# The V rows of five of nine expert tiles are read as one whole table and multiplied with weight matrices made from one-hot rows

**Profile.** The page is one execution under the profiler, slowest core; times in us unless marked ns, Lnnn a source line. Parts: engine busy times, 40 slices in busy tenths (PEclk is TensorE's granted clock), DMA queues, the critical chain, the costliest instruction groups (busy, mean ns, idle before and its releaser), DMA issues.

```text
span 4610.3 us, 46291 instructions
## 1 busy us (share of the span) xinstructions
PE 3486.6 (76%) x16122; PEld 1731.9 (38%) x16122; DVE 2734.5 (59%) x6463; ACT 911.3 (20%) x1858; POOL 2441.7 (53%) x2375
## 2 busy tenths in 40 slices
PE   7989999989899898978898988998443344433456
PEld 4656755655356443544443554434100000000011
DVE  3443412788876768775568757777843565575410
ACT  3552310134423100133444222001000000000000
POOL 0000000275777565567776766655666666666665
PEclk9999999999999899999999988998655555555567
DMA  7774452799999999999998999999999899999998
GB/s 305 285 263 191 163 164 82 277 328 329 347 377 374 384 419 400 407 351 378 391 387 321 375 358 406 407 403 393 374 378 379 336 372 377 374 370 352 375 372 316
DMA packets 422693, 1572.17 MB, mean 341 GB/s; under 512 B 47720, under 2 KB 63464, under 8 KB 411328
## 3 DMA queue, kind: packets, MB, share of 16 engines
q0 software_dynamic: 340384, 1289.90, 72.2%
q1 hardware_dynamic: 78448, 271.38, 15.8%
q10 hardware_dynamic: 3632, 7.94, 0.5%
HBM read 1526.42 MB, written 42.61 MB: 340 GB/s over the span
## 4 chain that ended last, share of the span: by engine, by line
PE 42%; DVE 18%; POOL 11%; another core or an unknown queue 10%; issue 9%; DMA 8%; ACT 1%; ACTq 0%; DVEq 0%; SPq 0%; POOLq 0%
PE bank L2606 7%; DVE peer_u_ring L2712 6%; PE wide L1891 6%; DMA peer_v_ring<-in_peer_v,expertsT 5%; POOL peer_u_ring L2539 4%; PE wide L1460 4%; PE wide L808 4%; POOL peer_v_ring L2549 4%; PE wide L2233 4%; PE wide L1448 3%; PE wide L871 2%; POOL w_ring L2549 2%; DMA peer_u_ring<-in_peer_u,experts 2%; PE wide L881 2%
## 5 line engine op out<-in xcount | busy, mean ns | idle before, releaser
L2539 POOL DMA_INDIRECT peer_u_ring<-in_peer_u,experts x1098 | 1153.2, 1050 | 603.0 <-issue 299.5
L2549 POOL DMA_INDIRECT peer_v_ring<-in_peer_v,expertsT x840 | 881.9, 1050 | 515.1 <-PE bank L2606 222.6
L2712 DVE SCALAR_TENSOR_TENSOR peer_u_ring<-peer_u_ring,wide 128x1024 f32<-128x1024 f32 x654 | 781.7, 1217 | 408.0 <-DMA peer_u_ring<-in_peer_u,experts 325.8
L2606 PE MATMUL bank<-peer_v_ring,peer_lone 128*32 128x512 f32 x3360 | 607.6, 730 | 450.3 <-DMA peer_v_ring<-in_peer_v,expertsT 280.9
L2606 PE MATMUL bank<-w_ring,peer_lone 128*32 128x512 f32 x1056 | 303.5, 962 | 345.7 <-DMA w_ring<-in_peer_v,expertsT 199.5
L2712 DVE SCALAR_TENSOR_TENSOR peer_u_ring<-peer_u_ring,peer_h 128x1024 f32<-128x1024 f32 x444 | 532.4, 1219 | 15.0 <-DMA peer_u_ring<-in_peer_u,experts 9.9
L2606 PEld LDWEIGHTS bank<-peer_v_ring,peer_lone 128*32 128x32 f32 x3360 | 92.8, 117 | 791.3 <-issue 771.9
L2549 POOL DMA_INDIRECT w_ring<-in_peer_v,expertsT x264 | 252.3, 956 | 141.2 <-issue 74.6
L808 PE MATMUL wide<-hT,w_ring 128*128 128x384 f32 x768 | 271.5, 501 | 6.9 <-ACT hT L589 3.6
L2606 PEld LDWEIGHTS bank<-w_ring,peer_lone 128*32 128x32 f32 x1056 | 50.5, 140 | 582.0 <-issue 576.6
L1460 PE MATMUL wide<-w_ring,hT 128*128 128x256 f32 x1152 | 260.4, 383 | 0.2 <-issue 0.2
(11 more groups left out here) (332 smaller groups left out, 5204.5 us busy)
## 6 DMA issues: line engine op xcount, KB each, us to landing
w_ring<-in_weights SPq DMA_DIRECT2D x312, 512.0 KB
sb_kc<-in_kcT POOLq DMA_DIRECT2D x16, 2048.0 KB, 7.7
sb_vc<-in_vc POOLq DMA_DIRECT2D x16, 2048.0 KB, 8.6
peer_u_ring<-in_peer_u,experts POOLq DMA_INDIRECT x1098
mod_w<-in_w_ada SPq DMA_DIRECT2D x15, 1024.0 KB, 10.8
peer_v_ring<-in_peer_v,expertsT POOLq DMA_INDIRECT x840
mod_w_later<-in_w_ada SPq DMA_DIRECT2D x9, 1024.0 KB, 7.0
scores<-sel_sc SPq DMA_DIRECT2D x6, 1024.0 KB
```

The costliest lines, as they stand in the source:

```text
L2539: pool.indirect_dma_start(buffer, None, K.A["peer_u"], bass.IndirectOffsetOnAxis(ap=K.ids_of[:, j % CHOSEN, k:k + 1], axis=0)).then_inc(lo ...
L2549: pool.indirect_dma_start(buffer, None, K.A["peer_v"], bass.IndirectOffsetOnAxis(ap=K.ids_of_turned[:, j % CHOSEN, t:t + 1], axis=0)).then ...
L2606: last = pe.matmul(self.F.psum[strip:strip + 32, :], self.lone[:, mark - at:mark - at + 32], self.buffer("v", m)[0][:, c * HALF:(c + 1) * ...
L2712: dve.scalar_tensor_tensor(u, u, 1.0, h2, ALU.mult, ALU.mult, accum_out=self.dots[:, j % 2, k:k + 1]).then_inc(self.dot_done, 1)
```

**Timings so far.**

- time, median of 3: 4450.35 us (4444.53 to 4457.32)
- span of the profiled execution: 4610.3 us
- bytes moved, mean rate: 1572.17 MB, 341 GB/s
- gathers (queue 0): 1289.90 MB, 72.2% of 16 engines' span
- busy: PE, DVE, POOL, ACT: 3486.6, 2734.5, 2441.7, 911.3 us

**Task.**

```python
def peer_block(h, peer_wq, peer_keys, peer_u, peer_v):
    '''h: (n, D). Product-key retrieval over N_KEYS^2 single-neuron experts, PEER_HEADS heads.'''
    n = h.shape[0]
    q = (h @ peer_wq).reshape(n, PEER_HEADS, 2, PEER_HALF)
    s = jnp.einsum('nhpd,hpkd->nhpk', q, peer_keys).astype(jnp.float32)
    sc, ix = lax.top_k(s, PEER_TOPK)
    cand = (sc[:, :, 0, :, None] + sc[:, :, 1, None, :]).reshape(n, PEER_HEADS, PEER_TOPK * PEER_TOPK)
    cid = (ix[:, :, 0, :, None] * N_KEYS + ix[:, :, 1, None, :]).reshape(n, PEER_HEADS, PEER_TOPK * PEER_TOPK)
    top, pos = lax.top_k(cand, PEER_TOPK)
    eid = jnp.take_along_axis(cid, pos, axis=-1)
    g = jax.nn.softmax(top, axis=-1)
    act = jax.nn.gelu(jnp.einsum('nhkd,nd->nhk', peer_u[eid], h).astype(jnp.float32))
    w = (g * act).astype(h.dtype)
    return jnp.einsum('nhk,nhkd->nd', w, peer_v[eid])
```

**Modification.** For tiles 3, 4, 5 (set 0) and 6, 7 (set 1) no V rows are gathered. Their experts' numbers and weights are kept. After the last stage, between slots 778 and 1060 for set 0 and 1062 and 1262 for set 1, a dense product takes their place. An expert's number is 128 i + j. For half of the j at a time, and eight tokens of a tile at a time (a "build" unit), VectorE makes for each of a token's 128 experts a one-hot row over the 64 j times its weight; ScalarE (with Abs and Relu) and VectorE make one-hot rows over the 128 i; one TensorE matmul per token multiplies the two, and ScalarE copies the eight results from PSUM bank 6 into a weight matrix in SBUF. Then, for each j (a "chunk" unit), 128 rows of the V table (0.52 MB) come in by a plain DMA through 4 buffers and are multiplied with the weights of all tiles of the set, two matmuls of 512 columns for each tile, summed in PSUM over all 128 j. The units are laid over the slots by two estimates, BUILD and CHUNK. The U rows of tiles 6, 7, 8 and the V rows of tile 8 are still gathered in the same slots. The gathers' extra 8 buffers become 4, used by tile 8 alone; ids and gates are kept for 2 tiles instead of 4; the dot product after slot 754 reads h from SBUF instead of a copy in PSUM.

```diff
-CHOSEN = 4
+CHOSEN, NAMED = 4, 2
 CHOICE_PIECES = 4
+K_MORE = 4
+DENSE = ((3, 4, 5), (6, 7))
+DENSE_SLOTS = ((778, 1060), (1062, 1262))
+KEPT_WEIGHTS = 4
...
+LAST_STAGE_SLOT = SLOTS * GROUPS[-1].first - MARGIN
+DENSE_TILES = [j for tiles in DENSE for j in tiles]
+def is_summed(j):
+    return j not in DENSE_TILES
+def summed_before(j):
+    return sum(is_summed(t) for t in range(j))
...
+            users[NU + m % NV].append(("v", m))
+        for k in range(P):
+            at = k % (NU + K_MORE)
+            users[(at + self.TURN) % NU if at < NU else NV + at].append(("v", P * summed_before(TILES - 1) + k))
...
+        return s < LAST_STAGE_SLOT and not any(self.K.leave_banks(G) <= s < self.K.take_banks(G) for G in GROUPS[1:])
     def free_ids(self, dve, j):
-        if j >= CHOSEN:
-            dve.wait_ge(self.v_used, P // 2 * (j - CHOSEN + 1))
+        if j >= NAMED:
+            dve.wait_ge(self.dot_done, SLOTS * (j - NAMED + 1))
...
-            if 0 <= j < TILES:
+            if 0 <= j < TILES and is_summed(j):
...
+        first, rest = DENSE
+        self.dense.begin(sp)
+        self.dense.stream(sp, 0, P)
+        self.dense.stream(sp, P, P + self.dense.BUFFERS)
+        for j in first:
+            self.store_late(sp, j)
+            sp.wait_ge(self.late_out, 16 * (j - first[0] + 1))
+            self.load_late(sp, j + 1)
+        self.dense.used(sp, P - 1)
+        for j in range(rest[0] + 1, TILES):
+            self.load_late(sp, j)
+        self.dense.stream(sp, P + self.dense.BUFFERS, 2 * P)
+        for j in range(rest[0], TILES):
+            self.store_late(sp, j)
+        sp.wait_ge(self.late_out, 16 * (TILES - first[0]))
...
+            self.dense.tensor(pe, s)
...
+        if is_summed(j):
+            if j:
+                act.wait_ge(self.lone_ready, 8 * summed_before(j))
+            kept = self.wT[:, :]
+        else:
+            kept = self.dense.keep_weights(act, j)
...
+    HALVES, COLS, BATCH, FEW = 2, NKEYS // 2, 8, 4
+    A_RING, B_RING, BUFFERS = 3, 2, 4
+    BUILD, CHUNK = 3.4, 0.92
+    LEAD, END_STEP = 3, 8
...
+        self.ones = room.sb("dense_a", [P, self.A_RING, self.FEW, P])
+        self.cols = room.sb("dense_b", [P, self.B_RING, self.BATCH, self.COLS])
+        self.iota = room.sb("dense_iota", [P, P])
+        tall = max(len(tiles) for tiles in DENSE)
+        self.W = Arena(K.nc, (SBUF_TO - 4 * tall * self.COLS * P) // 32 * 32, SBUF_TO).sb("dense_w", [P, tall, self.COLS, P])
...
+        out = {}
+        for d, tiles in enumerate(DENSE):
+            units = []
+            for half in range(self.HALVES):
+                units += [("build", d, half, b, self.BUILD) for b in range(P // self.BATCH * len(tiles))]
+                units += [("chunk", d, half, c, self.CHUNK * len(tiles)) for c in range(self.COLS)]
+            lo, hi = DENSE_SLOTS[d]
+            total, done = sum(u[-1] for u in units), 0.0
+            for kind, d, half, n, cost in units:
+                out.setdefault(lo + int((hi - lo) * done / total), []).append((kind, d, half, n))
+                done += cost
+        return out
...
+        return n % 4 != 3 if n < 2 * self.HALVES * self.batches(0) else n % 2 == 0
...
+    def stream(self, sp, lo, hi):
+        by_second = self.K.A["peer_v"].rearrange("(i j) n -> j i n", j=NKEYS)
+        for n in range(lo, hi):
+            if n == 0:
+                sp.wait_ge(self.peer.v_used, P // 2 * summed_before(DENSE_TILES[0]))
+            if n >= self.BUFFERS:
+                self.used(sp, n - self.BUFFERS)
+            sp.dma_start(self.row_buffer(n), by_second[n % P]).then_inc(self.row_in[n % self.BUFFERS].sem, 16)
...
+    def build(self, pe, d, half, b):
+        K = self.K
+        bank = K.banks[6]
+        if d == 0 and half == 0 and b == 0:
+            pe.wait_ge(self.peer.dot_done, LAST_STAGE_SLOT)
+            bank.begin(pe, "dense_w", signals=False)
+        r = self.batch(d, half, b)
+        pe.wait_ge(*self.b_ready.at(r + 1))
+        if r:
+            pe.wait_ge(*self.w_kept.at(r))
+        for a in range(2):
+            n = self.few(d, half, b, a)
+            pe.wait_ge(*self.made(n))
+            for t in range(self.FEW):
+                at = self.COLS * (self.FEW * a + t)
+                last = pe.matmul(bank.psum[:, at:at + self.COLS], self.ones[:, n % self.A_RING, t, :], self.cols[:, r % self.B_RING, self.FEW * a + t, :], start=True, stop=True)
+            last.then_inc(self.w_full.sem, 1)
+    def add_chunk(self, pe, d, half, c):
+        j, tiles = self.COLS * half + c, range(len(DENSE[d]))
+        n = P * d + j
+        if j == 0:
+            pe.wait_ge(self.peer.dot_done, LAST_STAGE_SLOT)
+            for i in tiles:
+                for h in range(2):
+                    self.acc(i, h).begin(pe, ("acc", d, i, h))
+        if c == 0:
+            pe.wait_ge(*self.w_kept.at(self.batch(d, half, self.batches(d) - 1) + 1))
+        pe.wait_ge(*self.row_in[n % self.BUFFERS].at(16 * (n // self.BUFFERS + 1)))
+        for i in tiles:
+            for h in range(2):
+                last = pe.matmul(self.acc(i, h).psum, self.w_of(d, i)[:, c, :], self.row_buffer(n)[:, h * HALF:(h + 1) * HALF], start=(j == 0), stop=(j == P - 1))
+                if j == P - 1:
+                    last.then_inc(self.acc(i, h).full, 1)
+        if j < P - 1:
+            last.then_inc(self.chunk_used.sem, 1)
...
+    def scalar(self, act, s):
+        for kind, d, half, n in self.units.get(s + self.LEAD - 1, ()):
+            if kind == "build":
+                self.hot_rows(act, d, half, n)
+                if n:
+                    self.keep_built(act, d, half, n - 1)
+            elif n == 0:
+                self.keep_built(act, d, half, self.batches(d) - 1)
+        for d, tiles in enumerate(DENSE):
+            for i, j in enumerate(tiles):
+                if s == DENSE_SLOTS[d][1] + self.END_STEP * i:
+                    self.keep_sums(act, d, i, j)
+    def hot_rows(self, act, d, half, b):
+        i, at = self.place(d, b)
+        mine = [a for a in range(2) if self.by_act(self.few(d, half, b, a))]
+        if half == 0 and b == 0:
+            act.wait_ge(*self.key_steps.at(4 * (sum(len(t) for t in DENSE[:d + 1]))))
+            if d == 0:
+                act.wait_ge(*self.iota_in.at(16))
+        for a in mine:
+            n = self.few(d, half, b, a)
+            if n >= self.A_RING:
+                act.wait_ge(*self.w_full.at(n - self.A_RING + 1))
+            for t in range(self.FEW):
+                token = at + self.FEW * a + t
+                last = act.activation(self.ones[:, n % self.A_RING, t, :], self.iota[:, :], ACT.Abs, bias=self.first_key[:, i, token:token + 1], scale=-1.0)
+            last.then_inc(self.abs_done.sem, 1)
+        for a in mine:
+            n = self.few(d, half, b, a)
+            act.wait_ge(*self.abs_done.at(self.made_by_act(n)))
+            act.activation(self.ones[:, n % self.A_RING], self.ones[:, n % self.A_RING], ACT.Relu, bias=1.0, scale=-1.0).then_inc(self.a_by_act.sem, 1)
...
+        act.wait_ge(*self.w_full.at(self.few(d, half, b, 1) + 1))
+        built = self.K.banks[6].psum.rearrange("p (t j) -> p j t", t=self.BATCH)
+        act.activation(self.w_of(d, i)[:, :, at:at + self.BATCH], built, ACT.Copy).then_inc(self.w_kept.sem, 1)
...
+    def vector(self, dve, s):
+        for kind, d, half, n in self.units.get(s + self.LEAD, ()):
+            if kind == "build":
+                if half == 0 and n == 0:
+                    self.set_keys(dve, d)
+                self.hot_columns(dve, d, half, n)
...
+        out, tokens = self.cols[:, r % self.B_RING], slice(at, at + self.BATCH)
+        shape = [P, self.BATCH, self.COLS]
+        iota = self.iota[:, half * self.COLS:(half + 1) * self.COLS]
+        dve.tensor_tensor(out, iota.unsqueeze(1).broadcast_to(shape), self.second_key[:, i, tokens].unsqueeze(2).broadcast_to(shape), ALU.is_equal).then_inc(self.b_equal.sem, 1)
+        for a in range(2):
+            n = self.few(d, half, b, a)
+            if not self.by_act(n):
+                if n >= self.A_RING:
+                    dve.wait_ge(*self.w_full.at(n - self.A_RING + 1))
+                token, few = at + self.FEW * a, [P, self.FEW, P]
+                dve.tensor_tensor(self.ones[:, n % self.A_RING], self.iota[:, :].unsqueeze(1).broadcast_to(few),
+                                  self.first_key[:, i, token:token + self.FEW].unsqueeze(2).broadcast_to(few), ALU.is_equal).then_inc(self.a_by_dve.sem, 1)
+        weights = K.kept_wT[:, DENSE_TILES.index(j) % KEPT_WEIGHTS, tokens]
+        dve.wait_ge(*self.b_equal.at(r + 1))
+        dve.tensor_tensor(out, out, weights.unsqueeze(2).broadcast_to(shape), ALU.mult).then_inc(self.b_ready.sem, 1)
```

More of the change, by code:

```diff
@@ L2417 @@
 class Peer:
-    REFILL, MORE_FROM = 16, 5
+    REFILL = 16
     TURN = SLOTS % (NU + NV)
@@ L2765, in vector, with __init__, at, planned @@
                 next(pieces)
+            self.dense.vector(dve, s)
             yield
```

(159 more changed lines are left out.)

108 lines of the change are left out of this document (62 added, 46 removed).

**After the run.** Slower: a run takes 13.3% more time than it did.

The changed kernel takes 5049.01 us (median; 5032.63 to 5052.95) against 4450.89 us: ratio 1.1332, 95% interval 1.1311 to 1.1354, 598 us slower. It moves fewer bytes (1371.29 MB in place of 1572.17 MB) and TensorE is the engine that fills the time. The profiled execution of the kernel before that the rows were read from was 160 us longer than the kernel's time, so a second one is shown among the experiments, and what lies in which part is counted from that.

A forecast was written before the change was run, and what follows sets the result against it. TensorE with full DMA engines was taken to bound the kernel up to the last stage's end, the DMA engines after it. Savings of 120 and 20 us, together 140, gave 4310 us, between 4170 and 4440.

The forecast's parts named there:

- the price of a table product: After the last stage: matmuls of 0.46 us each, two to three tiles' pairs a piece, under the 2.8 us of its transfers.
- The transfers of the table: After the last stage: 256 table pieces, each 2.8 us for 1.0 MB of transfers at 375 GB/s, 707 us.
- The builds: After the last stage: one-hot work costs VectorE 3.6 us per batch of eight tokens, times 160 is 576 us.
- The rival that was named: After the last stage: batches without overlap at low clock, 5 us, chunks at half clock; 250 us more, 4530 us; slower 0.16.
- The first part: 2400 to 3230 us, to the last stage's end: 246 V gathers and 72 us of matmuls go; 710 us, 120 less.
- the last part: 3230 to 4610 us, after the last stage: about 1360 us against 1380, 20 less.
- head and tail: After the last stage: 75 us beside the one-hot work and the table pieces.

**Why the prediction was wrong.**

Forecast were 4310 us, 140 us faster; measured were 5049 us, 598 us slower. The main cause is the time of the f32 products of the table against the weight matrices on TensorE: they fill four stretches of 1140 us together, in which TensorE is busy without a gap (1,280 products of 0.865 us are 1107 of it, the rest are V sums of tile 8). With one bf16 product in the place of each and all else unchanged the kernel took 4560 us, 489 us less. With half of the f32 products left out it took 4571 us. The products that build the matrices are the second cause: with those alone in bf16 it took 4894 us, 155 us less. With both in bf16 it took 4414 us, 0.8% faster than the kernel before.

**The step that failed: the price of a table product.** The forecast put a product of 512 columns at 0.46 us, the busy time of a group over its count. A piece of the table (128 of its rows, times the weights of three or two tiles, two products for each tile) then needs at most 2.8 us of TensorE, and the pieces were held to be bound by transfers, 2.8 us each, 707 us in all (256 times 2.8 is 717; the slip changes nothing). But an f32 matmul stands in the trace as two records; the count was of records. In the changed kernel a product takes 0.865 us (332.00 us for 384), a piece for three tiles 5.2 us, and the four table stretches 1140 us. The check was at hand before the run: 9 tiles of 64 token pairs call four matmuls a pair, 2,304 calls, and the kernel before has 4,608 records of them (3,360 + 1,056 + 192):

```profile
L2606 PE MATMUL bank<-peer_v_ring,peer_lone 128*32 128x512 f32 x3360 | 607.6, 730 | 450.3 <-DMA peer_v_ring<-in_peer_v,expertsT 280.9
L2606 PE MATMUL bank<-w_ring,peer_lone 128*32 128x512 f32 x1056 | 303.5, 962 | 345.7 <-DMA w_ring<-in_peer_v,expertsT 199.5
...
L2606 PE MATMUL bank<-peer_u_ring,peer_lone 128*32 128x512 f32 x192 | 46.9, 730 | 20.9 <-issue 15.3 <-DMA peer_u_ring<-in_peer_v,expertsT 5.1
```

The Trainium skill, FP8 and Floating Point Precision, section TensorE Precision Notes, says that true f32 makes four passes through the array, and the Trainium skill, TensorE: Matmul & The Clock Gate, section Back-to-back issue gap, gives N / 2.4 + 2.5 ns for an isolated matmul, 216 ns at 512 columns. Four of these are an estimate of 0.863 us from these two pages of the Trainium skill, with which the measured 0.865 us agrees; one bf16 product took 0.23 us. The same section of the Trainium skill gives about 131 ns at 512 columns for matmuls in a stream with their weight loads, which four times over would be an estimate of 0.52 us; the products here are such a stream, and the measurement does not agree with that figure.

**The transfers of the table** were sized about rightly for a kernel that is bound by them: forecast 707 us at 375 GB/s, measured 637 us with bf16 products and 655 us with half of the f32 ones left out, at 380 to 412 GB/s. It is what the change would have got had TensorE been out of the way.

**The builds** (one-hot rows and the small products that make the weight matrices of them, eight tokens a batch, 160 batches) were put at 3.6 us a batch, 576 us; they took 705 us, 4.4 us a batch. The forecast counted VectorE alone. In three of the four build stretches the granted clock stood at 0.50 or 0.51, the lower level, and eight products with their weight loads took 3.65 us of a batch of 4.6 us in the first of them. With bf16 products, and nothing else changed in the builds, they took 560 us, so TensorE had set the pace, and VectorE was busy 149 of the first 150.5 us: the forecast's term, once TensorE is taken out. The one build stretch at a clock of 0.98, which also had fewer instructions of VectorE beside it (92 in place of 259), took 2.95 us a batch.

**The rival that was named** (slow batches at the low clock, table products at half the clock, 4530 us) was half right. Three of the four build stretches did run at 1.2 GHz, but the builds took 4.4 us a batch and not 5; the table products ran at 0.99 of 2.4 GHz and were slow all the same. Its sum was also too small for its own terms: table pieces for three and two tiles at twice 2.76 and 1.84 us in place of 2.8 are about 460 us more, and 160 batches at 5 us in place of 3.6 are 224 more, some 680 us and not 250 (and 250 on top of 4310 is 4560, not 4530). Carried through, that is an estimate of some 4990 us; that it lies near the 5049 measured is luck, since in the table the clock was not the cause.

**The first part** was forecast to shrink by 120 us, because 129 MB and 72 us of matmuls go. It shrank by 149 us: the last stage ends at 3086 us against 3235 us in a second profiled execution of the kernel before. TensorE's busy time there fell from 741.7 to 598.4 us, 143 us and not 72, the same error of two records for one matmul, here on the other side. That 120 came near 149 is partly luck: the forecast also let the time in which TensorE is idle fall from 97 to 50 us, and it fell from 93 to 88. With those transfers alone left out of the kernel before, and the matmuls kept, it took 4396 us, 59 us less, and the last stage ended 48 us earlier, although the DMA share beside the stages had been 0.98. So the transfers without the matmuls give less than half of that gain; no run left out the matmuls and kept the transfers, so how the rest divides is not shown.

**From the profiled execution to the time.** The forecast took the last part as 1380 us at 365 GB/s, from an execution that was 160 us longer than the kernel's time, and assumed that a difference carries over. In an execution as long as the time, that part is 1217 us at 406 GB/s. With its table term taken at that rate too, 661 us in place of 707, the forecast would have had about 1312 us against 1217, and with its 120 us from the first part a gain of some 25 us in place of 140: an estimate from its own terms. That is near what the kernel did when all its new products were bf16 and the transfers limited the table: its last part took 1326 us, its time was some 37 us under that of the kernel before. So the 140 us were out of reach even with cheap products. With this base the account of the change closes: the first part -149 us, the last part from 1217 to 1945 us, +728, together +579 us of spans, beside 598 us in the times. Of the 748 us by which the forecast missed the change of the last part, 433 lie in the table stretches, 129 in the builds, 163 in the base and the rest in head and tail.

**What to carry to other kernels.**

Before a matmul's price is read from a group of records, count the calls in the code against the records in the trace; here f32 products were two records each, and one took 0.865 us where a bf16 product took 0.23, 3.8 times as long. A dense product in place of a gather trades bytes for TensorE time: per tile 128 x 2 products of 0.865 us are 221 us, plus its builds, where 67 MB of gathers at 406 GB/s are 165 us (estimates from the rates measured here). Here it lost 598 us in f32 and won 0.8% in bf16. And where the profiled execution is several per cent longer than the time, take it for one more uncertainty and give the base its own bound, above all for a stage limited by transfers.

**What the runs showed of the hardware.**

The granted clock of TensorE was 0.50 to 0.51 (1.2 GHz) through the first three build stretches, although TensorE counts as busy 174.65 of the first one's 221.20 us; the 64 us before it, with TensorE busy 2.01 us, had 0.54. In each table stretch, where it never idles, it was 0.99 or 1.00, and in the last build stretch, with the sums of tile 8 beside it, 0.98. Weight loads of 128 f32 columns and the products behind them are slower at the lower level (min, median, max in ns; the first two rows are builds, mostly at the low clock, the others table products):

```profile
L2987 PEld LDWEIGHTS wide<-dense_b,dense_a x2560: 186/333/338, 3150.5 to 4745.2; 128*128 128x128 f32 x197
L2987 PE MATMUL wide<-dense_b,dense_a x2560: 219/421/476, 3150.5 to 4745.2; 128*128 128x64 f32 x197
```

```profile
L3003 PEld LDWEIGHTS wide<-peer_v_ring,dense_w x2304: 186/190/338, 3372.9 to 5000.0; 128*128 128x128 f32 x192
L3003 PE MATMUL wide<-peer_v_ring,dense_w x2304: 592/592/1220, 3372.9 to 5000.5; 128*128 128x512 f32 x192
```

A bf16 product whose two operands are views of every second 16-bit word started every 0.23 us at 512 columns. A quarter of the 0.865 us of an f32 product is 0.216 us, so the bf16 product took 6% more than a quarter; bf16 operands without the step were not run at this size.
